# A two-layer diffusion block on one core: scan with held distances, gate rows spread over two stages, folded position transforms, another order at the expert entries

## The chip, the cores and the metric

The kernel runs on one core of a Trainium2 chip. The metric is the device time of one execution in microseconds (us). The engines are TensorE (PE in the profile, its weight loads PEld), VectorE (DVE), ScalarE (ACT), GpSimd (POOL) and SyncE (SP). Each has its own queue of instructions, and they wait for each other through semaphores. SBUF and PSUM addresses are laid out by hand: nearly every SBUF tensor is a view of one tensor `arena`, every PSUM tensor a view of `banks` (8 banks of 512 fp32 columns).

## The reference, cut to what matters

Two layers work on 512 latent tokens and 256 context tokens of width 1024. Layer 0 mixes tokens by Fourier groups and a state-space scan in both directions, layer 1 by attention. After each comes PEER: every token picks 16 of 16384 experts in each of 8 heads, and the rows `u` and `v` of those experts are gathered from memory.

```
fourier_mix: out = fft2(f, axes=(positions, channels), norm="ortho").real     # 4 groups of 128 channels
ssd_chunked: (chunks of 128 positions, 16 heads of 64 channels, 4 groups of 4 heads, state 128)
  seg    = a_cs[l] - a_cs[s];  decay = exp(where(l >= s, seg, -inf))
  y_diag = (cb * decay) @ xd;  y_off = (cc @ h_prev) * exp(a_cs)
  state  = state * exp(a_cs[last]) + bc.T @ (to_end * xd)
  each direction: context first (from a zero state), then the latent tokens from its final state
ssd_out:  rms_norm(y * silu(z), per group of 256 channels) * ssd_norm
merge:    concatenate([fourier_mix(f), ssd_out(y, z)]) @ w_out               # K = 512 + 1024
peer:     q = h @ wq; s = q . keys; 16 best of each side, 16 best of the sums -> experts, gates
          act = gelu(u[experts] . h) * softmax(gates);  out = sum act * v[experts]
```

## The kernel before, in words

The program is a row of stages, each a block with one hand-written instruction list per engine, so the order of the work is the order of the Python loops. Tokens lie in tiles of 128: four latent, two context.

**`project_stage`** multiplies by `w_in` in chunks of 512 columns that go through two slots (`RO`, two times `SLOT`). Twenty units of 128 output columns come first (4 Fourier, 16 convolved), then the step sizes `dt` (32 columns), which take a turn in the ring as chunk 5, then `z` in chunks 6 and 7 (L450). ScalarE copies the four Fourier units out.

**`fourier_stage`** does the channel transform (L623), then the position transform (L635): for each of 4 groups and each of latent and context, products of all 128-row tiles with tables of cosines and sines as wide as the sequence (512 or 256 columns).

**`ssd_stage`** has 48 steps: 2 directions, 6 chunks, 4 groups. In a step PE makes the scores `C.B` (L817), adds up in a PSUM bank a mask of large negative numbers (L820) and the cumulated decays of four heads (L823), then the four head products (L843), the product with the state (L845) and the state's update (L849), and a piece of a later layer's modulation (L133, in 40 of the 48 steps). ScalarE takes four `Exp` (L742), VectorE multiplies by the scores (L754) and does the sums for `y` and the state (L767 to L774), GpSimd scales the inputs (L802, L805). Both directions' states are cleared at the start.

**`gate_stage`** then gates all six tiles (L900), sums squares on ScalarE (L928), takes root and reciprocal (L932, L904), scales the rows (L910), turns them (L950) and copies them with the gain (L937 on ScalarE, four more pieces on VectorE).

**`peer_block`** is called for both layers and opens with the entry: per tile two halves of the output projection (L1545; 12 products of 512 columns each in layer 0, 8 in layer 1), norm and turn of the rows (L1555), then for the first heads of tile 0 the queries (L1594), scores (L1604), the choice of the experts on VectorE, softmax on ScalarE (L1742). Query weights `wq` and `keys` come through two slots by SP. Then a loop of POS positions of 4 experts: GpSimd issues the gathers (L1531, 1 MB each, `u` and `v` of one expert for 128 tokens) into 12 slots, VectorE makes the dot products with `u` (L1947), ScalarE a Gelu and four diagonals (L1804, L1812), PE the products with `v` (L1671), which free the slots. The slots lie where the projection's weights are: in layer 0 no gather starts before the last projection has been added (L1838); in layer 1 eight of twelve slots are free earlier. The number of heads chosen in the entry is `EARLY`, 4 in layer 0 and 2 in layer 1; later heads are chosen in the loop.

## Time and profile before

| | |
|---|---|
| median of 3 runs | 4521.0 us (4516.69 to 4523.26) |
| profiled execution | 4527.93 us, of which its span 4526.1 us |
| PE / DVE / ACT / POOL busy | 3097.1 / 2871.1 / 1085.6 / 1491.7 us |
| front and projections of layer 0 | to 364 us |
| Fourier stage | 364 to 411 us |
| scan | 411 to 597.3 us |
| gates | 597.3 to 626.8 us |
| entry of layer 0's PEER, then its gathers | 626.8 to 782.4, to about 2780 us |
| attention of layer 1 | about 2780 to 3110 us |
| entry of layer 1's PEER, then its gathers | 3110 to about 3220, to the end |

Stretches are read from the span's start. "Busy" counts an engine's instructions; a share of DMA of 1 means that all 16 DMA engines moved data all the time. An fp32 product appears as two records of PE, so a count of 24 stands for 12 products.

### The profile page before, as it was taken

Reading aid. Unit: us, or ns where it says so; the run is one execution under the profiler, and the core shown is the slowest. Engines: PE = TensorE matmul, PEld = TensorE weight load, DVE = VectorE, ACT = ScalarE, POOL = GpSimd, SP = SyncE. Lnnn points to the kernel's source line nnn. Section 1 sums busy time; section 2 is a strip of 40 time slices with the busy share of each in tenths; the row PEclk is TensorE's granted clock in tenths of the full one; section 3 lists DMA queues with packets and bytes.
Section 4 is the critical chain, followed back from the end, with each engine's and each line's share of the span. In section 5 each row is a group of like instructions: output and inputs, shape, how many; then the busy total and the mean of one; then the engine's idle time right before and its main releaser. Section 6 shows DMA issues by size and latency. Waiting matters only on the chain. (4 is left out here: it accounts for less than half of the span.)

```text
span 4526.1 us, 38384 instructions
## 1 busy us (share of the span) xinstructions
PE 3097.1 (68%) x12512; PEld 1370.6 (30%) x12512; DVE 2871.1 (63%) x6909; ACT 1085.6 (24%) x2958; POOL 1491.7 (33%) x1384
## 2 busy tenths in 40 slices
PE   7999979555665565655566565999766665555555
PEld 3645545322222222221222122565422222111111
DVE  1524745777778778775555554664788888555554
ACT  2121222222222222221122211463322222111111
POOL 0001300343443443444344442000344444444443
PEclk9999989787887887777788877999888777777777
DMA  4113731999999999999999996101999999999998
GB/s 167 39 38 124 251 127 58 420 420 415 411 418 414 412 416 410 415 414 422 419 420 421 419 421 283 38 1 37 381 419 420 413 414 405 422 422 421 422 421 348
DMA packets 229660, 1488.59 MB, mean 329 GB/s; under 512 B 25932, under 2 KB 31532, under 8 KB 59220
## 3 DMA queue, kind: packets, MB, share of 16 engines
q0 software_dynamic: 184320, 1342.26, 71.7%
q1 hardware_dynamic: 43764, 139.82, 8.5%
q10 hardware_dynamic: 1376, 4.06, 0.2%
q8 instruction: 100, 1.64, 0.1%
q14 instruction: 100, 0.82, 0.0%
HBM read 1483.76 MB, written 2.28 MB: 328 GB/s over the span
## 5 line engine op out<-in xcount | busy, mean ns | idle before, releaser
L1671 PE MATMUL banks<-arena 128*64 128x512 f32 x5120 | 1604.2, 787 | 1322.3 <-ACT arena L1812 1245.2
L1531 POOL DMA_INDIRECT arena<-experts,arena x1280 | 1419.8, 1109 | 2484.1 <-PE banks L1671 1601.0
L1947 DVE CUSTOM_DVE_ANT_0 arena<-arena 128x1024 f32<-128x1024 f32 x1280 | 1544.1, 1224 | 931.2 <-DMA arena<-experts,arena 912.0
L1671 PEld LDWEIGHTS banks<-arena 128*64 128x64 f32 x5120 | 445.8, 180 | 2389.7 <-ACT arena L1812 1398.1
L1804 ACT ACTIVATE arena<-arena 128x4 f32<-128x4 f32 x320 | 66.1, 206 | 2017.2 <-DVE arena L1947 1993.2
L1812 ACT ACTIVATE arena<-arena 128x64 f32<-128x64 f32 x1280 | 339.4, 335 | 28.3 <-DVE arena L1935 0.4
L1594 PE MATMUL banks<-arena 128*128 128x128 f32 (+2 forms) x1280 | 296.3, 386 | 4.7 <-DMA arena<-wq 2.9
L1594 PEld LDWEIGHTS banks<-arena 128*128 128x128 f32 x1280 | 205.5, 194 | 90.1 <-issue 22.1
L427 PE MATMUL banks<-arena 128*128 128x512 f32 (+1 forms) x640 | 210.3, 488 | 1.8 <-PEq L201 1.8
L1545 PE MATMUL banks<-arena 128*128 128x512 f32 x416 | 183.9, 599 | 2.3 <-PEq L891 1.5
L427 PEld LDWEIGHTS banks<-arena 128*128 128x128 f32 x640 | 121.2, 191 | 87.3 <-issue 79.7
L796 POOL MEMSET arena<- 128x2048 f32 x1 | 1.8, 1809 | 358.8 <-POOLq L610 358.8
L1804 ACT ACT_TABLE_LOAD x86 | 110.3, 1283 | 1.5
L1935 DVE TENSOR_TENSOR arena<-arena 128x512 f32<-128x512 f32 x160 | 109.8, 686 | 0.0
L1545 PEld LDWEIGHTS banks<-arena 128*128 128x128 f32 x416 | 78.5, 192 | 96.6 <-issue 96.5
L1947 DVE DVE_READ_ACCUMULATOR2_ANT arena<- 128x1 f32 x1280 | 105.6, 83 | 0.0
L1742 ACT ACTIVATE arena<-arena 128x16 f32<-128x16 f32 x80 | 17.3, 216 | 364.0 <-DVE arena L1887 364.0
L1742 ACT ACT_TABLE_LOAD x80 | 102.6, 1283 | 1.4
L1218 DVE TENSOR_REDUCE arena<-banks 128x1 f32<-128x768 f32 x64 | 61.2, 956 | 60.8 <-PE banks L1181 58.9
L1181 PE MATMUL banks<-arena 96*128 96x512 f32 (+1 forms) x256 | 98.5, 510 | 1.5 <-PEq L1016 1.5
L540 DVE TENSOR_SCALAR arena<-arena 128x772 f32<-128x772 f32 x16 | 10.9, 682 | 133.4 <-ACT arena L499 133.4
L450 PE MATMUL banks<-arena 128*128 128x512 f32 x192 | 85.0, 603 | 6.2 <-DMA arena<-l_w_in 6.2
(240 smaller groups left out, 3133.5 us busy)
## 6 DMA issues: line engine op xcount, KB each, us to landing
arena<-l_w_ada SPq DMA_DIRECT2D x48, 1024.0 KB, 4.9
arena<-wq SPq DMA_DIRECT2D x80, 512.0 KB
arena<-experts,arena POOLq DMA_INDIRECT x1280
arena<-l_w_in SPq DMA_DIRECT2D x7, 2048.0 KB, 8.9
arena<-l_w_out SPq DMA_DIRECT2D x4, 1536.0 KB, 12.7
arena<-keys SPq DMA_DIRECT2D x40, 128.0 KB
arena<-l_w_o SPq DMA_DIRECT2D x4, 1024.0 KB, 8.4
arena<-gates SPq DMA_DIRECT2D x6, 512.0 KB, 6.5
```

Of the source, the lines that this page charges most:

```text
L427: i = pe.matmul(o[:, a:b], wt[:, k, (u % 4) * P:(u % 4 + 1) * P], ht[:, k, a:b], start=(k == 0), stop=(k == KD - 1))
L450: i = pe.matmul(core["ps"][:, n % 4, :], ht[:, k, t * P:(t + 1) * P], wt[:, k, :], start=(k == 0), stop=(k == KD - 1))
L1181: i = pe.matmul(o[:, a:b], qt[0:QK, h, q * P:(q + 1) * P], kt[0:QK, h, a:b], start=True, stop=True)
L1531: pool.indirect_dma_start(slots[u % NS], None, tbl, bass.IndirectOffsetOnAxis(ap=expert[:, c % RING, k:k + 1], axis=0)).then_inc(land[u % ...
L1545: i = pe.matmul(core["ps"][:, c, :], lhs(k, t), wcols[c][:, k, :], start=(k == 0), stop=(k == K - 1))
L1594: i = pe.matmul(core["ps"][:, 2 + side, 0:len(g) * P], wq[:, side, k, :], ht[:, k, g[0] * P:(g[-1] + 1) * P], start=(k == 0), stop=(k == K ...
L1671: mm = pe.matmul(core["ps"][QS * j:QS * j + QS, c, :], diag[:, g % 2, k, :], v[:, D + c * 512:D + (c + 1) * 512], start=(g % (NB * PH) == ...
L1742: act.activation(raised, shifted, ACT.Exp, accum_out=total[:, 0:1]).then_inc(exd["sem"], up(exd))
L1804: act.activation(gel[:, s], dots[:, s], ACT.Gelu).then_inc(gl["sem"], up(gl))
L1812: ins = act.activation(diag[:, g % 2, j, :], gated[:, b // 2, b % 2 * BATCH + j, :], ACT.Copy, scale=gel[:, b * BATCH + j:b * BATCH + j + 1])
L1935: dve.tensor_tensor(gated[:, n % 2], ident2.unsqueeze(1).to_broadcast([P, TOPK // 2, QS]), bcast(gate[:, c % RING, n % 2 * 8:n % 2 * 8 + 8 ...
L1947: dve.tensor_tensor_reduce(u, u, rep[i // PH % 2][:, k % NQ, :], 1.0, 0.0, ALU.mult, ALU.add, dots[:, k:k + 1]).then_inc(dot["sem"], up(dot))
```

## The change

- Projection: the `dt` weights get a place of their own and are loaded at the start; chunks 6 and 7 come as the next in the ring. VectorE copies the Fourier units out, and writes sums and differences of the two halves of the positions.
- Fourier: from those sums the even outputs, from the differences the odd ones; tables have half the rows.
- Scan: ScalarE takes `Relu(-(x) + a)` as distance, held at zero outside the triangle, then one `Exp` over 512 columns; the triangle is multiplied into the scores instead of the mask product. Eight scalar-tensor-tensor instructions of 64 columns replace four wide ones. The first chunk of each direction has no product with the state, the last no update. In the last 20 steps, tiles 5 to 1 are multiplied by `zs` and their squares summed.
- Gates: `gate_stage` does tile 0 only; tiles 1 to 5 are scaled, turned and copied in the entry of layer 0. The first half of `w_out` is loaded at the end of the scan.
- Entries: `EARLY` is 2 in both layers; heads 2 to 5 are queried in the first positions of the loop. The choice of head 0 stands between the projections of tiles 1 and 2. In layer 1 the first dot products and diagonals come before the last tile's projection. Each softmax in the loop stands behind the diagonals of its position.

```diff
@@ project_stage
-    plan = [(c % 2, first[c], first[c]["base"]) if c < 2 else (c % 2, ring[c % 2], at(ring[c % 2], 16 * (c // 2)))
-            for c in range(8)]
+    use = {2: (0, 1), 3: (1, 1), 4: (0, 2), 6: (1, 2), 7: (0, 3)}
...
+            sp.dma_start(wdt, w[:, :, starts[5]:starts[5] + 2 * HEADS]).then_inc(dl["sem"], up(dl, 16))
...
+            for u in range(NF):
+                dve.wait_ge(mm["sem"], at(mm, u + 1))
+                o = pair(core, 2 * (u % 2))
+                for a, h in ((0, LAT // 2), (LAT, CTX // 2)):
+                    dve.tensor_copy(ft[:, u, a + h:a + 2 * h], o[:, a + h:a + 2 * h]).then_inc(fh["sem"], up(fh))
...
@@ fourier_stage
+                for odd in range(2):
+                    for t in range(tiles):
+                        for part in range(2):
+                            a = part * L + odd * H
+                            i = pe.matmul(core["ps"][:, 4 + n % 4, odd * H:(odd + 1) * H],
+                                          uv[:, first + odd * tiles + t, g * 256 + part * P:g * 256 + (part + 1) * P],
+                                          tb[:, t, a:a + H],
...
@@ ssd_stage
-                                       ACT.Exp, bias=NAC[:, t, c:c + 1])
-                i.then_inc(eo["sem"], up(eo))
+                                       ACT.Relu, bias=KAC[:, t, c:c + 1], scale=-1.0)
+                i.then_inc(dd["sem"], up(dd))
+                act.wait_ge(dd["sem"], at(dd, n + 1))
+                act.activation(E[:, n % 2, :], E[:, n % 2, :], ACT.Exp, scale=-1.0).then_inc(eo["sem"], up(eo))
+                if n - 3 in gated_at:
...
+                dve.tensor_tensor(CM[:, n % 2, :], core["ps"][:, 2 + n % 2, 0:P], tri[:, r, :],
+                                  ALU.mult).then_inc(cm["sem"], up(cm))
...
+                if not opening[n]:
+                    for h in range(HG):
+                        i = dve.scalar_tensor_tensor(
+                            out=part(yg, h), in0=part(core["ps"][:, 4 + n % 2, GW:2 * GW], h),
+                            scalar=EAC[:, t, c + h:c + h + 1], in1=part(yg, h), op0=ALU.mult, op1=ALU.add)
...
+                for j in range(2):
+                    if n - j in gated_at:
+                        gate(gated_at[n - j], j)
...
-                pe.matmul(core["ps"][:, n % 2, :].rearrange("p (h l) -> p h l", l=P), ident_bf,
-                          neg[:, r:r + 1, :].to_broadcast([P, HG, P]), start=True, stop=False)
...
+                if not opening[n]:
+                    i = pe.matmul(core["ps"][:, 4 + n % 2, GW:2 * GW], bct[:, SG + g, t * P:(t + 1) * P],
...
@@ peer_block
-    EARLY = tiles - 2
+    EARLY, AHEAD = 2, 6
...
+                if g + EARLY < AHEAD:
+                    for side in range(2):
+                        query(g + EARLY, side)
...
+                if layer == 1:
+                    gate_identity(0)
+                    dot_batch(0)
+                    gate_out(t, 0)
...
```

One step of the scan on TensorE, as it stood before (the names are told above).

```order
L817 MATMUL banks<-arena 128x128
L820 MATMUL banks<-arena 128x512
L823 MATMUL banks<-arena 128x512
L843 MATMUL banks<-arena 128x64 x4
L845 MATMUL banks<-arena 128x256
L849 MATMUL banks<-arena 128x256
L133 MATMUL banks<-arena 32x512 x4
```

The same step now: L884 scores, L887 decays, L901 heads, L904 product with the state, L909 its update, L132 modulation.

```order
L884 MATMUL banks<-arena 128x128
L887 MATMUL banks<-arena 128x512
L901 MATMUL banks<-arena 128x64 x4
L904 MATMUL banks<-arena 128x256
L909 MATMUL banks<-arena 128x256
L132 MATMUL banks<-arena 32x512 x4
```

The mask product is gone. VectorE's step before:

```order
L754 TENSOR_TENSOR arena<-arena,banks 128x512
L767 TENSOR_TENSOR arena<-banks,arena 128x256
L769 TENSOR_TENSOR arena<-arena,banks 128x256
L770 TENSOR_TENSOR arena<-arena 128x256
L773 TENSOR_TENSOR arena<-arena 128x256
L774 TENSOR_TENSOR arena<-arena,banks 128x256
```

VectorE's step now: L799 scores by triangle, L805 by decay, L821 `y` from the state, L829 the state, L835 `y` from the heads.

```order
L799 TENSOR_TENSOR arena<-banks,arena 128x128
L805 TENSOR_TENSOR arena<-arena 128x512
L821 SCALAR_TENSOR_TENSOR arena<-banks,arena 128x64 x4
L829 SCALAR_TENSOR_TENSOR arena<-arena,banks 128x64 x4
L835 TENSOR_TENSOR arena<-arena,banks 128x256
```

Six instructions became eleven shorter ones, and the wide product takes both inputs from SBUF. TensorE at layer 1's entry before, from the first projection to the first choice (L1569 spreads rows, L1580 spreads a choice):

```order
L1545 MATMUL banks<-arena 128x512 x24
L1555 MATMUL banks<-arena 128x128 x8
L1545 MATMUL banks<-arena 128x512 x8
L1594 MATMUL banks<-arena 128x128 x16
L1569 MATMUL banks<-arena 64x128 x32
L1545 MATMUL banks<-arena 128x512 x8
L1604 MATMUL banks<-arena 128x128 x2
L1555 MATMUL banks<-arena 128x128 x8
L1545 MATMUL banks<-arena 128x512 x8
L1594 MATMUL banks<-arena 128x128 x16
L1580 MATMUL banks<-arena 64x16 x4
```

The same stretch now: L1608 projection, L1629 turn, L1668 query, L1678 scores, L1643 spread of rows, L1654 spread of a choice.

```order
L1608 MATMUL banks<-arena 128x512 x24
L1629 MATMUL banks<-arena 128x128 x8
L1608 MATMUL banks<-arena 128x512 x2
L1668 MATMUL banks<-arena 128x128 x16
L1608 MATMUL banks<-arena 128x512
L1678 MATMUL banks<-arena 128x128 x2
L1608 MATMUL banks<-arena 128x512 x5
L1643 MATMUL banks<-arena 64x128 x16
L1608 MATMUL banks<-arena 128x512 x4
L1643 MATMUL banks<-arena 64x128 x16
L1654 MATMUL banks<-arena 64x16 x4
```

The scores of head 0 now follow 27 products of the projection rather than 40, and its choice is spread after 36 rather than 48. TensorE at the head of layer 0's entry now, where L1619 turns the gated rows of tiles 1 to 5:

```order
L1608 MATMUL banks<-arena 128x512 x12
L1619 MATMUL banks<-arena 128x128 x16
L1608 MATMUL banks<-arena 128x512 x12
L1619 MATMUL banks<-arena 128x128 x16
L1608 MATMUL banks<-arena 128x512 x6
L1619 MATMUL banks<-arena 128x128 x8
L1608 MATMUL banks<-arena 128x512 x6
L1629 MATMUL banks<-arena 128x128 x8
```

Before, this place held 36 products of L1545 and then the eight of L1555, with no turns of gated rows between them.

## Rows read from the trace of the kernel before

**Rows 1.** Busy time by stretch: length, PE, PEld, DVE, ACT, POOL, clock, DMA, GB/s.

```profile
411.00:597.30 186.30, 182.43 (x1108) 103.69 (x1108) 138.66 (x301) 55.79 (x193) 69.90 (x97) 0.99 0.67 234
597.30:626.80 29.50, 8.64 (x48) 7.15 (x49) 20.73 (x39) 18.58 (x74) 0.00 (x0) 0.62 0.60 214
626.80:782.40 155.60, 154.38 (x584) 83.30 (x585) 62.18 (x209) 30.36 (x69) 0.03 (x1) 0.99 0.15 49
782.40:2780.00 1997.60, 1189.04 (x4745) 456.95 (x4743) 1378.85 (x3386) 456.61 (x1331) 850.72 (x768) 0.80 1.01 416
...
3200.00:3210.00 10.00, 5.51 (x21) 3.61 (x21) 9.76 (x35) 6.15 (x14) 0.00 (x0) 0.50 0.68 277
3210.00:3220.00 10.00, 10.00 (x74) 5.10 (x72) 8.98 (x26) 3.03 (x8) 6.71 (x6) 0.94 0.62 216
```

**Rows 2.** Costliest groups of the page: the `z` projection.

```profile
L450 PE MATMUL banks<-arena 128*128 128x512 f32 x192 | 85.0, 603 | 6.2 <-DMA arena<-l_w_in 6.2
```

**Rows 3.** Timeline, TensorE in the Fourier stage: start, us, instruction.

```profile
375.53 34.61 PE L635 MATMUL banks<-arena 128*128 128x512 f32 x96 [0.88 <-DVE arena L645]
```

**Rows 4.** Timeline, TensorE in one step of the scan.

```profile
422.92 0.38 PE L820 MATMUL banks<-arena 128*128 128x512 bf16 x1
423.24 0.39 PE L823 MATMUL banks<-arena 24*128 24x512 bf16 x1
...
424.49 0.65 PE L845 MATMUL banks<-arena 128*128 128x256 f32 x2
...
424.98 0.59 PE L849 MATMUL banks<-arena 128*128 128x256 f32 x2
...
425.50 1.06 PE L133 MATMUL banks<-arena 128*32 128x512 f32 x8
```

**Rows 5.** Groups by shape, VectorE in the scan: busy, mean ns, idle before.

```profile
L773 DVE TENSOR_TENSOR arena<-arena 128x256 f32<-128x256 f32 x48 | 33.6, 700 | 1.6
L754 DVE TENSOR_TENSOR arena<-arena,banks 128x512 f32<-128x512 f32 x48 | 33.0, 687 | 39.8 <-ACT arena L742 39.4 <-issue 0.3
L770 DVE TENSOR_TENSOR arena<-arena 128x256 f32<-128x256 f32 x48 | 20.4, 425 | 0.0
```

**Rows 6.** The same on GpSimd.

```profile
L805 POOL TENSOR_TENSOR arena<-arena 128x256 f32<-128x256 f32 x48 | 38.9, 810 | 3.8
```

**Rows 7.** Timeline, short instructions on VectorE in layer 0's entry.

```profile
776.69 0.17 DVE L1895 TENSOR_SCALAR arena<-arena 128x16 uint32<-128x16 uint32 x1
776.78 0.17 DVE L1897 TENSOR_SCALAR arena<-arena 128x16 uint32<-128x16 uint32 x1
```

**Rows 8.** Timeline, gate stage.

```profile
597.68 6.90 DVE L900 TENSOR_TENSOR arena<-arena 128x1024 f32<-128x1024 f32 x6 [0.33 <-PEq L704]
...
609.64 1.28 ACT L932 ACT_TABLE_LOAD   x1
...
623.64 1.68 PE L950 MATMUL banks<-arena 128*128 128x128 f32 x8 [1.08 <-DVE arena L910]
625.36 1.14 ACT L937 ACTIVATE arena<-banks,arena 128x128 f32<-128x128 f32 x4 [1.62 <-PE banks L950]
```

**Rows 9.** Timeline, TensorE in layer 0's entry.

```profile
659.77 1.04 PE L1555 MATMUL banks<-arena 128*128 128x128 f32 x8
...
779.81 3.73 PE L1594 MATMUL banks<-arena 128*128 128x128 f32 x32
```

**Rows 10.** Page, DMA issues: count, KB each.

```profile
arena<-wq SPq DMA_DIRECT2D x80, 512.0 KB
...
arena<-keys SPq DMA_DIRECT2D x40, 128.0 KB
```

**Rows 11.** Timeline, GpSimd in layer 1's entry.

```profile
3167.60 0.94 POOL L1531 DMA_INDIRECT arena<-experts,arena  x1 [399.13 <-DVE arena L1923]
...
3211.77 0.94 POOL L1531 DMA_INDIRECT arena<-experts,arena  x1 [24.68 <-PE banks L1671]
```

**Rows 12.** Chain of waits in layer 1's entry: start, us, what.

```profile
3186.46 11.92 DMA arena<-wq
```

## Prediction before the run

> **What bounds the kernel now.** I read the busy times by stretch first [rows 1]. The reader should see two kinds of stretch. In the gathers of layer 0 the DMA share is 1.01 for 1997.6 us at 416 GB/s, while TensorE, VectorE and GpSimd are busy 60, 69 and 43%: 768 gathers at 2.60 us each. There only bytes cost time, and a faster engine buys nothing. In front of both gather loops the DMA engines are nearly idle: the layer 0 entry has a share of 0.15 and TensorE busy 154.38 of 155.60 us, the scan has TensorE busy 182.43 of 186.30. So a microsecond taken from the projections, the Fourier stage, the scan, the gates or an entry moves all gathers forward, and one taken inside the loops does not count. The gate stage is a third case: TensorE does 8.64 of 29.50 us there, and the time is a chain of VectorE, ScalarE and TensorE [rows 1, 8]. Last, at layer 1's entry the DMA share falls to 0.68 and 0.62 in two slices of 10 us [rows 1], because GpSimd stands 24.68 us until the first products with `v` free a slot [rows 11].
>
> The sum is made against the profiled execution, 4527.9 us. The median of the runs is 6.9 us lower, and I take that off at the end.
>
> **Projection: −8.** The `z` products wait 6.2 us for their weights [rows 2], since `dt` holds a slot of the ring. With `dt` in its own place, chunk 6 takes its slot two chunks sooner, and this wait goes. I add 2 us because I expect the products behind the wait to start at half the clock, as the gate stage shows after idle time (0.62 granted on average) [rows 1]. Bounds: 6 to 8. The Fourier copies become six VectorE instructions a unit; a unit gives TensorE eight products in two bank halves, far longer than six instructions of at most 0.43 us [rows 5], so I cost them at nothing; uncovered they would be 4 × 2.5 = 10.
>
> **Fourier positions: −17.** Same number of products, half the columns: 34.61 us [rows 3] become 17.3. VectorE's copies have as many elements as before, written in strides of two; at twice their price the last one costs 0.4 more. Bounds −14 to −17.5.
>
> **Scan: −17.** TensorE sets the pace. From start to start the mask product takes 423.24 − 422.92 = 0.32 us, the product with the state 0.49, its update 0.52 [rows 4]. Of TensorE's 182.4 us [rows 1], 48 × 0.32 = 15.4 go, and the 8 opening steps save 8 × 0.49 = 3.9, the 8 closing ones 8 × 0.52 = 4.2: 158.9. I keep the 3.9 us of waits that there are, and add a table load between `Relu` and `Exp` at the first step, 1.28 [rows 8]: 164.
>
> Does VectorE keep up? Its wide product costs 0.69 [rows 5]. A 64-column instruction is not in the trace. Between 0.17 us at 16 columns [rows 7] and 0.425 at 256 [rows 5] it would take 0.22, and as short ones start 0.09 apart at 0.17 each [rows 7], they overlap by 0.08: 0.14 from start to start (bounds 0.09 and 0.22). Eight are 1.1. With the triangle product (128 columns, about 0.29) and the last addition (0.41, as its like at 256 columns), a step is 0.29 + 0.69 + 1.1 + 0.41 = 2.5 us, against TensorE's 182.4/48 − 0.32 = 3.5 in a full step. ScalarE does four `Exp` in 55.8/48 = 1.16 now [rows 1]; one more over 512 columns, bounded by one and by four of them, 0.29 to 1.16, leaves it under 2.4. So both hide, except in the last 20 steps, where five times two gate products of 512 columns (0.69 each) bring one step in four to 3.9, and ScalarE's squares (1.8 a tile) delay decays: 5 × 0.6 = 3. With about 2 for the tail after the last product the stage is 164 + 5 = 169 of 186.3. Bounds: −21 (no loss at all) to +5 (short ones at 0.25 and the wide product at 1.3).
>
> On the wide product a row and a rule meet. L773 and L770 have the same shape, but 0.700 against 0.425; L773 stands beside GpSimd's L805, which takes 0.810 [rows 5, 6]. So meeting costs about 0.28 here, and the wide product, which now reads two SBUF inputs, may take up to 1.1. At 1.1 a step is 2.9 and still hidden. The Trainium skill, "SBUF — State Buffer", section "SBUF: two separate sides", calls the port pair of the two engines an exclusive lock, which an operation with two SBUF inputs takes against a GpSimd operation that reads SBUF, so that the other "fully blocks". By it the wide product would be up to a whole L805 late, 1.5; the trace so far shows a stretch of a third of that.
>
> **Gates: −21.** Tile 0 stays: 0.33 to start, one product 6.90/6 = 1.15, squares (609.64 − 598.83)/6 = 1.8, the table load 1.28, two roots, levels and a reciprocal 0.8, scaling 1.15, turns 1.68, copies 1.14 [rows 8], less 0.5 of overlap: 8.8 of 29.5. The weights of the output projection now start in the scan's last steps, so they are not late. Bounds −18 to −22.
>
> **Layer 0's entry: −4.** Two heads' queries leave the path: 2 × 3.73 = 7.5 [rows 9], with them their scores, 8 records at 0.117 = 0.9. Five tiles of turned gate rows come in, 40 records at 0.117 = 4.7. Scaling and copying those rows on VectorE and ScalarE lies beside the projection (62.18 and 30.36 busy of 155.6 [rows 1]). Bounds −6 to +3, the second if the projection waits for a copy in each tile (5 × 1.4).
>
> **Layer 0's gathers: +6.** Only two heads, not four, are queried before the last projection, and two slots of weights bring one more; so the weights of two heads now come beside the gathers. A head has two loads of 512 KB and one of 128 KB [rows 10], 1.18 MB; 2.36 MB at 416 GB/s are 5.7 us. Bounds 0 to 8. Softmax behind the diagonals costs nothing while DMA is full.
>
> **Layer 1's entry: −13.** Head 0's choice is spread after 36 products, not 48; 12 × 2 × 0.443 (85.0/192 [rows 2]) = 10.6 us, and a turn less is in front: the first gather comes 11 to 16 us before 3167.6 [rows 11]. Eight slots are free then; 8 × 2.6 = 21 us, landed by 3177. Four more come when the last projection is done, about 3182 as now, and land by 3182 + 4 × 2.6 = 3192. Dot products and diagonals of position 0 are made by then, so the first slots come free by 3186 to 3188, and the DMA goes on without a break. Before, the thirteenth gather came at 3211.8 [rows 11]. The gain is at most 3211.8 − 3192 = 19.6; from it I take 5.7 for two heads' weights that used the idle DMA, and 1 for a stall. Bounds −3 to −18.
>
> **Sum.** −8 − 17 − 17 − 21 − 4 + 6 − 13 = −74: 4454 for the profiled execution, 4447 on the scale of the median.
>
> **Rivals.**
> - VectorE sets the scan's pace. Every step has GpSimd's two products against two more VectorE operations with SBUF inputs. With the wide product at 1.3 and short ones at 0.23 a step takes 0.29 + 1.3 + 0.41 + 8 × 0.23 = 3.84, 48 of them 184: the scan gains 2, and the total is 4462. For it: the lengthened L773 [rows 5]; against it: VectorE had 47 us idle, and its stretch was 0.28, not 0.6. Chance 0.18.
> - At layer 1's entry another wait takes the place of the slots. The load of query weights took 11.92 us beside gathers [rows 12]; with gathers running earlier, more loads are slow, and TensorE waits for them in the first positions, where it frees slots late. If all 13 go, 4460. Against it: head 1 is chosen already, so 32 gathers are supplied, 83 us. Chance 0.12.
> - Slower: with two heads ahead in layer 0, not four, a late choice holds GpSimd back. To end slower the loops must lose over 83 us (74 and 9 for the bound), 1.7 us in each of 48 heads' 41.6 us. It decides where VectorE, 69% busy [rows 1], is over 100% in a head; it would need 13 us more work, and the change moves none into the loop but four queries' answers. Time 4530 or more. Chance 0.03.
> - Better: no loss in the scan (−21), the gathers' weights hidden (0 to −2) and the entry at −18: 4433. Chance 0.06.
>
> **How the numbers follow.** The forecast has the remaining 0.61, with its own range of 4439 to 4456. The range of 8 in 10 reaches from 4434, the better case, to 4474, where both middle rivals meet (4447 + 15 + 13 = 4475). A difference of 0.2%, 9 us, is what a measurement of this kernel tells from none. All cases but the slower one are over 40 us faster; same gets 0.02 for half of what lies between, faster 0.95, slower 0.03.
>
> **What would show it.** Right: no idle time in front of the `z` products; the position transform at 17 us; the scan near 169 with TensorE over 92% busy; the gate stage under 10; a first gather of layer 0 about 67 us earlier, hence near 715; layer 1's DMA share at 1 from 3182 − 61 on. Wrong: short instructions at 0.2 or more from start to start, TensorE waiting for VectorE in the scan, a DMA share under 1 in either loop, or a wait for query weights at layer 1.

## The result, and the profile after

The changed kernel takes 4480.6 us (median of 4 runs, 4479.9 to 4490.55), the kernel before 4522.1 in the same session: a ratio of 0.991, 95% interval 0.990 to 0.992. The forecast was 4447 with a range of 4434 to 4474, so the direction was right and the gain little more than half of it. The profiled executions are 4527.9 and 4479.9 us, 48 apart against 74 forecast. The medians are 41.5 apart; the profiled execution of before lay 5.8 above its median (6.9 above that of the three runs that the forecast went by) and that of after 0.7 below, and no run here explains that.

Where the 48 us come from, by stage, in the profiled executions:

| term | forecast | measured | how |
|---|---|---|---|
| projection | −8 | −10.5 | ends at 353.5, was 364.0 |
| Fourier positions | −17 | −17.1 | stage of 29.9, was 47.0 |
| scan | −17 | −9.1 | 177.2, was 186.3 |
| gates | −21 | −20.4 | 9.1, was 29.5 |
| layer 0's entry | −4 | −5.0 | 150.6, was 155.6 |
| layer 0's gathers | +6 | +18.9 | first gather to attention 2059.7, was 2040.8 |
| layer 1's entry and gathers | −13 | −4.8 | the rest |

(Attention's first product starts at 2823.16 in the kernel before and at 2779.96 after. The section on time before put that border at about 2780. Of the forecast's figures only the 2.60 us of a gather was read from it; the DMA share is still 1.00 from 2760 to 2780 us and 0.17 in the 20 us behind, so that reading stands.)

The same view as [rows 1], of the kernel after, first by stage, then four slices of 10 us at the two openings:

```profile
383.40:560.60 177.20, 169.41 (x1028) 99.48 (x1028) 132.58 (x463) 94.21 (x281) 74.35 (x96) 0.96 0.75 259
560.60:569.70 9.10, 1.97 (x8) 1.58 (x9) 4.29 (x10) 4.55 (x15) 0.00 (x0) 0.50 1.03 379
569.70:720.30 150.60, 147.84 (x520) 75.71 (x520) 57.02 (x161) 30.50 (x74) 0.04 (x1) 0.99 0.11 37
720.30:2780.00 2059.70, 1288.11 (x4921) 493.83 (x4921) 1404.95 (x3483) 472.57 (x1367) 881.93 (x768) 0.79 0.99 407
...
770.00:780.00 10.00, 9.77 (x88) 6.96 (x86) 5.24 (x19) 2.21 (x9) 4.45 (x4) 0.91 0.62 214
800.00:810.00 10.00, 10.00 (x76) 7.54 (x72) 3.90 (x8) 1.83 (x8) 3.74 (x4) 0.87 0.48 172
3128.00:3138.00 10.00, 9.43 (x36) 4.57 (x35) 8.40 (x21) 4.66 (x9) 0.00 (x0) 1.00 0.61 256
3188.00:3198.00 10.00, 6.98 (x49) 5.10 (x50) 5.75 (x12) 5.68 (x13) 0.62 (x1) 0.81 0.63 258
```

The reader should see a DMA share of 0.62 and 0.48 at 50 and 80 us after layer 0's first gather, where the kernel before never fell below 1. Summed over fifteen slices of 10 us from 10 us after the first gather, the idle DMA time ("idle 0" below) is 12.5 us after and 0 before; the like sum of layer 1 ("idle 1", from 5 us after its first gather) is 13.7 after and 7.1 before.

The parts that came as forecast: the `z` products no longer wait (against [rows 2]; by line, same columns), and the position transform has half its time (against [rows 3]).

```profile
L454 PE MATMUL banks<-arena 128*128 128x512 f32 x192 | 83.2, 593 | 0.0
```

```profile
365.00 17.62 PE L652 MATMUL banks<-arena 128*128 128x256 f32 x96 [0.88 <-DVE arena L662]
```

Now the opening of layer 0's loop. TensorE's timeline of after; L1771 are the products with `v`, L1668 the query of head 2:

```profile
747.79 5.41 PE L1771 MATMUL banks<-arena 128*64 128x512 f32 x16 [29.93 <-ACT arena L1931]
753.13 3.84 PE L1668 MATMUL banks<-arena 128*128 128x128 f32 x32
...
766.97 6.06 PE L1771 MATMUL banks<-arena 128*64 128x512 f32 x16 [8.21 <-ACT arena L1931]
...
779.67 3.60 PE L1771 MATMUL banks<-arena 128*64 128x512 f32 x16
...
791.20 3.78 PE L1668 MATMUL banks<-arena 128*128 128x128 f32 x16 [5.36 <-DMA arena<-wq]
```

The same place of the kernel before, with its first gather:

```profile
782.37 1.11 POOL L1531 DMA_INDIRECT arena<-experts,arena  x1 [191.44 <-DVE arena L1838]
...
807.58 5.69 PE L1671 MATMUL banks<-arena 128*64 128x512 f32 x16 [6.66 <-ACT arena L1812]
815.19 3.65 PE L1671 MATMUL banks<-arena 128*64 128x512 f32 x16
```

Before, the second products follow the first by 7.6 us, after by 19.2; four gathers land in 10.4. Counted from the first gather, the first products start at 25.2 us before and 27.5 after, the second at 32.8 and 46.7. The fourth products, at 802.35, stand behind a query that waits 5.36 us for its weights. ScalarE's timeline of after shows what the second products wait for (L1812 root of the last tile's norm, L1831 answer of head 2, L1849 its softmax, L1931 diagonals):

```profile
744.87 0.20 ACT L1812 ACTIVATE arena<-arena 128x1 f32<-128x1 f32 x1 [24.36 <-DVE arena L1978]
...
746.68 1.06 ACT L1931 ACTIVATE arena<-arena 128x64 f32<-128x64 f32 x4
755.22 0.28 ACT L1831 ACTIVATE arena<-banks 128x128 f32<-128x128 f32 x1 [7.48 <-PE banks L1668]
...
763.93 0.22 ACT L1849 ACTIVATE arena<-arena 128x16 f32<-128x16 f32 x1 [2.33 <-DVE arena L2023]
...
765.85 1.06 ACT L1931 ACTIVATE arena<-arena 128x64 f32<-128x64 f32 x4
```

Two things delay the products: the first diagonals stand behind a root that waits 24.36 us, for VectorE does that norm after eight dot products; and the second diagonals stand behind the answer, the choice and the softmax of a head whose query comes only after the first products. GpSimd's gathers, first of layer 0, then of layer 1 (against [rows 11]):

```profile
720.26 1.11 POOL L1591 DMA_INDIRECT arena<-experts,arena  x1 [167.17 <-DVE arena L1974]
...
751.74 0.94 POOL L1591 DMA_INDIRECT arena<-experts,arena  x1 [16.09 <-PE banks L1771]
...
771.42 1.65 POOL L1591 DMA_INDIRECT arena<-experts,arena  x1 [15.01 <-PE banks L1771]
...
3108.19 0.94 POOL L1591 DMA_INDIRECT arena<-experts,arena  x1 [381.05 <-DVE arena L2059]
...
3140.38 0.94 POOL L1591 DMA_INDIRECT arena<-experts,arena  x1 [22.48 <-PE banks L1608]
...
3164.14 1.64 POOL L1591 DMA_INDIRECT arena<-experts,arena  x1 [12.76 <-PE banks L1771]
```

In layer 1 the first gather comes 16.2 us earlier, counted from attention's first product, as forecast. GpSimd then stands 22.48 us for the last projection and 12.76 for the second products.

### The profile page after: what moved, and what is told of

Read it like the earlier page. It is cut to its first block and busy times, and to the rows that moved or that the text cites. A ratio compares the mean times of both kernels' runs of the same rounds, so it can differ in the third digit from the quotient of the medians.

```text
span 4478.1 us, 38467 instructions
## 1 busy us (share of the span) xinstructions
PE 3146.3 (70%) x12432; PEld 1378.7 (31%) x12432; DVE 2863.0 (64%) x7092; ACT 1119.2 (25%) x3004; POOL 1548.2 (35%) x1383
## 5 line engine op out<-in xcount | busy, mean ns | idle before, releaser
L1771 PE MATMUL banks<-arena 128*64 128x512 f32 x5120 | 1684.0, 819 | 1234.7 <-ACT arena L1931 1165.3
L1591 POOL DMA_INDIRECT arena<-experts,arena x1280 | 1471.9, 1150 | 2419.4 <-PE banks L1771 1572.2
L1771 PEld LDWEIGHTS banks<-arena 128*64 128x64 f32 x5120 | 462.6, 187 | 2359.3 <-ACT arena L1931 1347.5
L1931 ACT ACTIVATE arena<-arena 128x64 f32<-128x64 f32 x1280 | 340.5, 336 | 37.2 <-DVE arena L2071 0.8
L1668 PE MATMUL banks<-arena 128*128 128x128 f32 (+2 forms) x1280 | 296.4, 387 | 12.4 <-DMA arena<-wq 11.8
L1668 PEld LDWEIGHTS banks<-arena 128*128 128x128 f32 x1280 | 204.4, 194 | 103.3 <-issue 24.0
L869 POOL TENSOR_TENSOR arena<-arena 128x256 f32<-128x256 f32 x48 | 41.1, 856 | 423.8 <-POOLq L624 332.3
L1608 PE MATMUL banks<-arena 128*128 128x512 f32 x416 | 185.5, 600 | 2.3 <-PEq L952 1.5
L1608 PEld LDWEIGHTS banks<-arena 128*128 128x128 f32 x416 | 77.9, 192 | 92.4 <-issue 92.3
L776 ACT ACTIVATE arena<-banks,arena 128x128 f32<-128x128 f32 x192 | 54.7, 367 | 106.0 <-PE banks L887 106.0
L1849 ACT ACTIVATE arena<-arena 128x16 f32<-128x16 f32 x80 | 17.3, 216 | 248.6 <-DVE arena L2023 248.6
## 6 DMA issues: line engine op xcount, KB each, us to landing
arena<-experts,arena POOLq DMA_INDIRECT x1280, 17.6
```

What stands on the lines that cost most here:

```text
L1591: pool.indirect_dma_start(slots[u % NS], None, tbl, bass.IndirectOffsetOnAxis(ap=expert[:, c % RING, k:k + 1], axis=0)).then_inc(land[u % ...
L1608: i = pe.matmul(core["ps"][:, c, :], lhs(k, t), wcols[c][:, k, :], start=(k == 0), stop=(k == K - 1))
L1668: i = pe.matmul(core["ps"][:, 2 + side, 0:len(g) * P], wq[:, side, k, :], ht[:, k, g[0] * P:(g[-1] + 1) * P], start=(k == 0), stop=(k == K ...
L1771: mm = pe.matmul(core["ps"][QS * j:QS * j + QS, c, :], diag[:, g % 2, k, :], v[:, D + c * 512:D + (c + 1) * 512], start=(g % (NB * PH) == ...
L1849: act.activation(raised, shifted, ACT.Exp, accum_out=total[:, 0:1]).then_inc(exd["sem"], up(exd))
L1931: ins = act.activation(diag[:, g % 2, j, :], gated[:, b // 2, b % 2 * BATCH + j, :], ACT.Copy, scale=gel[:, b * BATCH + j:b * BATCH + j + 1])
```

## Experiments

All start from the changed kernel; the code is cut to what matters. "Theory A" and the other names are those of the expectations. The kernel before took 4522.1, 4527.0, 4518.5, 4524.8 and 4527.6 us in the sessions (its median, or its one run), so spans of different sessions compare to some 9 us; the ratio to before takes that out in part, and idle time and intervals within a run do not depend on it. "Stretch 0" runs from layer 0's first gather to attention's first product, "stretch 1" from layer 1's first gather to the end. In the third, eighth and eleventh runs, which leave the openings alone, they are 2058.2 to 2061.0 and 1370.3 to 1371.8; in the seventh, ninth and tenth, which share one order, they differ by up to 4 us.

| run | span | ratio to before | idle 0 | idle 1 | stretch 0 | stretch 1 |
|---|---|---|---|---|---|---|
| kernel before | 4526.1 | 1 | 0 | 7.1 | 2040.8 | 1358.5 |
| changed kernel | 4478.1 | 0.991 | 12.5 | 13.7 | 2059.7 | 1369.9 |
| first, head 2 earlier | 4482.7 | 0.9915 | 13.8 | 18.1 | 2061.4 | 1374.1 |
| second, short weights | 4476.9 | 0.989 | 17.6 | 18.4 | 2059.8 | 1366.8 |
| fourth, four heads in entry | 4481.1 | 0.990 | 11.8 | 15.5 | 2054.1 | 1370.0 |
| fifth, norm earlier | 4475.6 | 0.991 | 3.8 | 18.7 | 2049.8 | 1376.6 |
| sixth, both | 4465.1 | 0.989 | 2.2 | 16.3 | 2047.4 | 1370.1 |
| seventh, and diagonals first | 4451.7 | 0.986 | 0 | 8.0 | 2043.1 | 1360.9 |
| ninth, and the scan's edits | 4452.4 | 0.984 | 0 | 8.9 | 2041.8 | 1363.3 |
| tenth, the seventh again | 4458.9 | 0.985 | 0.2 | 8.9 | 2045.5 | 1363.1 |
| twelfth, diagonals first alone | 4462.6 | 0.986 | 7.0 | 8.2 | 2054.2 | 1360.6 |

**Head 2 earlier.**

```diff
 # TensorE, ahead of the loop; ScalarE the same with answer
+            for side in range(2):
+                query(EARLY, side)
+            for side in range(2):
+                scores(EARLY, side)
...
-                        query(g + EARLY, side)
+                        query(g + EARLY + 1, side)
```

> Both layers: query, scores and answer of head 2 stand ahead of the first products with v, and each of heads 3 to 5 one position earlier in the list than the changed kernel has them; nothing else differs. Theory A (the gathers starve at the opening of each loop because products, query, answer, choice, softmax and diagonals of one position form one chain of about 20 us, while four gathers land in 10): the idle DMA time in the first 120 us of layer 0's gathers falls from 12.5 us to under 5, in layer 1 from about 14 to under 8, and the time falls by 10 to 16 us. Theory B (TensorE waits for query weights that load beside the gathers): idle DMA time stays within 2 us of 12.5 and 14, time within 3 us.

Measured: ratio 0.9915 (0.9898 to 0.9932), idle time not lower. Theory A alone failed its forecast. ScalarE's timeline says why:

```profile
748.87 0.20 ACT L1816 ACTIVATE arena<-arena 128x1 f32<-128x1 f32 x1 [27.79 <-DVE arena L1983]
```

The root of the last tile's norm holds ScalarE, so the answer of head 2, moved behind it, gained nothing, and the first Gelu came later still.

**Short weights.**

```diff
-                sp.dma_start(wq[:, side], wq_d[:, 2 * events[e][0] + side]
+                k1 = 1 if 2 <= e < AHEAD else KD
+                sp.dma_start(wq[:, side, 0:k1], wq_d[:, 2 * events[e][0] + side, 0:k1]
```

> The loads of the query weights of heads 2 to 5 bring only one eighth of the bytes (so those queries multiply by what lay there); order unchanged. Theory A: the chain stays, idle DMA time at the opening of layer 0's gathers stays at 10 us or more, since the bytes that are missing only make the slots land sooner; the waits of TensorE for these weights (some 11.8 us in all) go; the time falls by at most 8 us. Theory B: idle DMA time falls under 4 us in each opening, and the time falls by 17 us or more (7.3 MB fewer at 420 GB/s are 17 us, with no idle time put in their place).

Measured: a span 1.2 us shorter, by the ratio some 8, and more idle time, not less. The second products still wait for ScalarE as long as before:

```profile
769.23 5.88 PE L1772 MATMUL banks<-arena 128*64 128x512 f32 x16 [8.21 <-ACT arena L1932]
...
791.45 3.78 PE L1669 MATMUL banks<-arena 128*128 128x128 f32 x16 [4.11 <-DMA arena<-wq]
```

Theory B's forecast failed: the bytes are not what starves the gathers, for of the 17 us of bytes that went most came back as idle DMA. The waits for query weights did not go, as had been expected, but fell from 11.8 us to 7.7 in all; so this run does not tell what these waits cost.

**Decays first in the scan.**

```diff
-                pe.matmul(core["ps"][:, 2 + n % 2, 0:P], bct[:, g, t * P:(t + 1) * P],
-                          bct[:, SG + g, t * P:(t + 1) * P], start=True, stop=True)
...
-                          start=True, stop=True).then_inc(fr["sem"], up(fr))
+                          start=True, stop=True)
+                pe.matmul(core["ps"][:, 2 + n % 2, 0:P], bct[:, g, t * P:(t + 1) * P],
+                          bct[:, SG + g, t * P:(t + 1) * P], start=True, stop=True).then_inc(fr["sem"], up(fr))
```

> In each step of the scan the product of the decays stands ahead of that of the scores. Theory C (the mask product that was removed hid the weight load of the product behind it, so that only 0.22 of its 0.32 us came free): a full step falls from 3.68 to about 3.58 us, the scan by 4 to 5 us. Rival D (a chain through ScalarE and VectorE sets the 3.68): it stays within 0.02, or grows where VectorE gets the scores later.

Measured: intervals between steps of 3.49 and 3.86 in turn, 3.06 instead of 3.25 in the opening chunks. The scan from first to last head product is 169.7 us, 168.3 in the changed kernel, where theory C expected 4 to 5 less. TensorE's own pace would be 3.49, and VectorE holds it in every other step; the eighth run tests that. VectorE's and GpSimd's timelines of this run (L805 the wide product, L869 GpSimd's first):

```profile
443.64 1.13 DVE L805 TENSOR_TENSOR arena<-arena 128x512 f32<-128x512 f32 x1 [1.10 <-ACT arena L780]
447.13 0.69 DVE L805 TENSOR_TENSOR arena<-arena 128x512 f32<-128x512 f32 x1 [0.29 <-ACT arena L780]
```

```profile
443.61 0.61 POOL L869 TENSOR_TENSOR arena<-arena 128x256 f32<-128x256 f32 x1 [1.97 <-PE banks L909]
...
447.47 0.82 POOL L869 TENSOR_TENSOR arena<-arena 128x256 f32<-128x256 f32 x1 [2.23 <-PE banks L909]
```

At 443.61 GpSimd starts first and keeps its 0.61, while the wide product takes 0.44 longer; at 447.13 VectorE starts first and keeps its 0.69, while GpSimd takes 0.21 longer.

**Four heads in layer 0's entry.**

```diff
-    EARLY, AHEAD = 2, 6
+    EARLY, AHEAD = (4, 6) if layer == 0 else (2, 6)
 # tiles 4 and 5: query and scores of heads 2 and 3 between the projections
```

> Layer 0 alone: four heads are queried and chosen in the entry, as in the kernel before, two in the first positions of the loop. Theory A: the first gather comes 9 to 10 us later (two queries and scores at 4.7 us on TensorE), idle DMA time at the opening falls from 12.5 to under 4, two heads' weights (5.7 us) leave the loop; attention starts 3 to 7 us earlier than in the changed kernel. If the choice is not what starves the gathers: the idle time stays over 9 and attention starts 2 to 5 us later.

Measured: the first gather at 732.3, 12 us later, idle time 11.8. From first gather to layer 1's first gather 2378.8, 2387.9 in the changed kernel: 9.1 won, 12 lost. Stretch 0 is 5.6 shorter, close to the 5.7 by which the prediction priced two heads' weights, and the idle time stays. How many heads are chosen in the entry does not decide the idle time; ScalarE still meets the root of the norm (17.78 us) and then an answer in each position.

**Norm earlier.**

```diff
 # VectorE, ahead of gate_identity(0); turn and columns ahead of the loop too
+            norm_rows(tiles - 1)
...
-                if g == 0:
-                    norm_rows(tiles - 1)
```

> Both layers: the last tile's norm, turn and column copies stand ahead of the first position of the loop; the changed kernel has the norm on VectorE behind eight dot products, and ScalarE's root of it ahead of the first Gelu. Queries as in the changed kernel. Theory E (in the first run the earlier query gained nothing because ScalarE stood 27.8 us at that root, so that the first products wait for eight gathers, not four): in layer 0 the first products with v start about 10 us earlier, at some 18 us after the first gather, not 27.5; idle DMA time at the opening falls from 12.5 to 4 to 8 us, as the chain of the next positions stays. If the chain alone decides (theory A): first products earlier, but idle time within 2 us of 12.5.

Measured: first products 16.8 us after the first gather (27.5 in the changed kernel), idle 0 from 12.5 to 3.8, where theory E had 4 to 8. From layer 0's first gather to layer 1's 10.3 us are won, but idle 1 rose to 18.7, which was not traced, and the time as a whole is the changed kernel's by the ratio.

**Norm and head 2 earlier.** The edits of the first and the fifth run together.

> The former and, as in the first run, head 2 queried ahead of the first products, heads 3 to 5 one position earlier. Theory E with A: idle DMA time at the opening of layer 0 under 3 us, in layer 1 under 8 us (from 13.7), span 12 to 18 us under that of the changed kernel. If weights beside gathers decide (theory B): idle time stays over 9 us in both.

Measured: idle 0 of 2.2 and a span 13 us shorter (11 by the ratio), as expected; idle 1 of 16.3 missed its 8.

**And the diagonals first.**

```diff
 # ScalarE, against the sixth run
+                if g == 0:
+                    diagonals(1)
                 if half_at(g) and half_at(g)[1] == 0:
                     softmax(half_at(g)[0])
+                if g + EARLY + 1 < AHEAD:
+                    answer(g + EARLY + 1)
```

> The former, and on ScalarE the diagonals of position 1 and each softmax stand ahead of the answer of the next head. Theory A: the second products start 3 to 6 us earlier than in the former, idle time a further 0 to 3 us lower. Rival: no difference, as TensorE's queries (3.8 us) fill the time.

Measured: idle 0 gone, idle 1 at 8.0, span 26.4 us shorter than the changed kernel (some 25 by the ratio). TensorE's timeline at layer 0's opening, and the busy times of the first 60 us:

```profile
739.31 6.02 PE L1776 MATMUL banks<-arena 128*64 128x512 f32 x16 [16.63 <-ACT arena L1934]
754.03 0.89 PE L1678 MATMUL banks<-arena 128*128 128x128 f32 x4 [4.93 <-ACT arena L1834]
754.85 5.09 PE L1776 MATMUL banks<-arena 128*64 128x512 f32 x16
```

```profile
720.00:780.00 60.00, 33.03 (x209) 20.89 (x209) 39.34 (x110) 14.47 (x41) 27.04 (x24) 0.81 1.00 407
```

The second products come 15.5 us behind the first. They no longer wait for diagonals, but stand in TensorE's queue behind scores that wait 4.93 us for ScalarE's answer; that left them 1.5 us earlier than in the sixth run, counted from the first gather, not the 3 to 6 expected. The DMA share is 1.00 where the changed kernel had 0.62 in a slice. The 3 us at most that were expected for layer 0's idle time fit (2.2 to 0); what had not been expected is layer 1, where the idle time halved.

**The mask in PSUM.**

```diff
-                dve.tensor_tensor(CM[:, n % 2, :], core["ps"][:, 2 + n % 2, 0:P], tri[:, r, :],
+                cmb = core["ps"][:, 2 + n % 2:3 + n % 2, 0:P]
+                dve.tensor_tensor(cmb[:, 0, :], cmb[:, 0, :], tri[:, r, :],
```

> Scan alone: decays ahead of the scores as in the third run, and the triangle is multiplied into the scores in place, in PSUM, so that the wide product has one SBUF input. Theory F (with decays first, TensorE could do 3.49 us a step, and in every other step the wide product meets GpSimd, takes 1.1 instead of 0.69 us and delays the state's addition): the wide product's mean falls from 0.87 to 0.70, all full steps take 3.49, the scan is 5 to 8 us shorter than in the changed kernel. Rival D: steps still alternate between 3.49 and 3.86, since the eight short instructions are what is late.

Measured: full steps at 3.49, up to 3.58 beside the gates. The wide product by line, in the third run (L805) and in this one (L806):

```profile
L805 DVE TENSOR_TENSOR arena<-arena 128x512 f32<-128x512 f32 x48 | 42.0, 874 | 34.1 <-ACT arena L780 33.1
```

```profile
L806 DVE TENSOR_TENSOR arena<-arena,banks 128x512 f32<-128x512 f32 x48 | 33.0, 688 | 36.3 <-ACT arena L780 35.1
```

Theory F holds for the steps. Yet the scan from first to last head product is 166.4 us, 1.9 shorter and not 5 to 8: two steps of 6.54 and 5.43 appear, the first of them at a wait for modulation weights. After that wait TensorE runs at its lower clock, so that eight head products take 1.81 us, 1.00 in the steps around. These two steps cost 5.0 us over two of 3.49, so without them the gain would be an estimated 6.9; the ninth run, with the same edit, does not have them.

```profile
531.02 1.84 PE L132 MATMUL banks<-arena 128*32 128x512 f32 x8 [1.73 <-DMA arena<-l_w_ada]
...
533.91 1.81 PE L902 MATMUL banks<-arena 128*128 128x64 f32 x8
```

**Openings and scan together.** The edits of the seventh and eighth runs, and `act.activation(..., ACT.Exp)` on one word in the Fourier stage.

> The seventh run's openings, the eighth's scan, and one Exp on ScalarE in the Fourier stage, so that its table is there when the scan begins. If the parts add: 26 us under the changed kernel for the openings, 2 to 4 for the scan's steps (its two steps that waited for modulation weights stay), 1.3 to 2 for the table at its start: a ratio to the kernel before of 0.984 to 0.986. If the scan now waits for the weights' DMA: 0.985 to 0.987, and the scan within 1 us of the changed kernel's.

Measured: ratio 0.9839 (0.9825 to 0.9852), median 4452.6. The first head product came 1.3 us earlier in the scan, as meant, but TensorE then stayed at its lower clock of 1.2 GHz (granted 0.50) to about 404 us. The same slice of the changed kernel and of this run:

```profile
394.00:399.00 5.00, 5.00 (x38) 2.69 (x37) 1.96 (x6) 3.26 (x10) 2.01 (x3) 1.00 0.88 290
```

```profile
394.00:399.00 5.00, 5.00 (x21) 2.83 (x20) 1.74 (x4) 1.77 (x5) 1.23 (x2) 0.50 0.65 215
```

From first to last head product the scan takes 166.7 us, 166.4 in the eighth run: against that run the low clock lengthens the first three intervals by some 5 us, as much as the two long steps did that are absent here. So the preloaded table gave nothing in this run. Why the clock stayed low is open.

**The seventh run's kernel, timed.**

> The seventh run's kernel once more, timed: a ratio to the kernel before of 0.984 to 0.987, against 0.991 of the changed kernel, if its 26 us come from the order at the openings; within 0.990 to 0.992 if the one run was a lucky one.

Measured: ratio 0.9854 (0.9840 to 0.9867), median 4459.0, against 0.991 of the changed kernel; the intervals do not touch.

**No gates in the scan.**

```diff
-    gated_at = {n: steps[n][1] for n in range(SG * TT + SG - 1, NS - 1, SG)}
+    gated_at = {}
```

> The changed kernel without the gate products and squares of tiles 1 to 5 in the scan (these tiles are left ungated). Theory G (they cost VectorE and ScalarE time that shows in the last steps): the last three intervals of the scan fall from 3.58, 3.66, 2.72 to about 3.0, 2.7, 2.4, the scan by 2 to 4 us. Rival: they lie beside TensorE, and the scan changes by less than 1 us.

Measured: the last three intervals are 2.89, 2.89, 2.71 (3.58, 3.66, 2.72 with gates), 1.5 us less. But the scan as a whole is 0.8 shorter, because two steps now wait for modulation weights, as one does in the eighth run; together they are 1.5 us over the pace of 3.68.

```profile
533.74 1.06 PE L132 MATMUL banks<-arena 128*32 128x512 f32 x8 [0.41 <-DMA arena<-l_w_ada]
538.49 1.06 PE L132 MATMUL banks<-arena 128*32 128x512 f32 x8 [1.00 <-DMA arena<-l_w_ada]
```

**Diagonals first alone.**

```diff
 # ScalarE
-                if layer == 0 or g:
+                if (layer == 0 or g) and g != 1:
                     diagonals(g)
+                if g == 0:
+                    diagonals(1)
                 if g + EARLY < AHEAD:
                     answer(g + EARLY)
```

> The changed kernel with one move: on ScalarE the diagonals of position 1 stand ahead of the answer of head 2 (all queries and the norm as in the changed kernel). Theory A with E: the second products of layer 0 start at some 38 us after the first gather instead of 46.7, so idle DMA time at the opening falls from 12.5 to 7 to 10 us, less than with all three moves (0). If this order alone is what starves the gathers: under 3 us.

Measured: second products 40.5 us after the first gather, idle 0 of 7.0, idle 1 of 8.2, span 15.5 us shorter. Of the 18 us of idle time that the three moves take from both openings this one call takes 11, and in layer 1 all. Its stretches are 5.5 and 9.3 us shorter than the changed kernel's, 14.8 of the 15.5; with all three moves the seventh run has 16.6 and 9.0. What idle time stays in layer 0 lies mostly where the third products come, and in front of them TensorE waits 2.85 and 3.67 us for query weights.

## Why the prediction was wrong

**The step that failed first** is "Layer 0's gathers: +6", with its premise that "only bytes cost time" inside the loops. That holds once twelve gathers are in flight and slots come back as fast as gathers land; it does not hold for the first four positions. I had put the loss of a late choice into the slower rival as a mechanism of all 48 heads, and asked only whether the engines' total work would fit. What decides is the length of one chain through four engines: products, query, answer, choice, softmax, diagonals, next products: 19.2 us for four slots that DMA fills in 10.4. Sixteen gathers last 16 × 2.60 = 41.6 us from the first; the second products, which free the next four slots, start at 46.7 in the changed kernel, at 32.8 in the kernel before and at 35.1 in the seventh run. The late root is not what the change lost, for the first products were nearly as late before (25.2 against 27.5); moving the norm forward, in the fifth run, gives the chain a start that the kernel before did not have either. The seventh run, with the norm, head 2 and the diagonals moved, takes the 12.5 us of idle time to 0, and its stretch 0 to 2043.1.

The other 6.4 of the 18.9 are near the term as it was forecast (5.7), and the fourth run's 5.6 agrees. But where the idle time is gone, stretch 0 is 1 to 5 us over that of the kernel before, not 6; so the split between idle time and bytes holds to some 4 us only.

The step from the profiled execution to the median failed too: 6.9 us were taken off, but the changed kernel's profiled execution lies 0.7 under its median. That is 7.6 of the 34 us by which the median misses 4447.

**"The DMA goes on without a break"** in layer 1 failed for the same reason. The first gather came as early as forecast and the thirteenth some 5 us after the last projection, as forecast; but 13.7 us of idle DMA time follow the first gather, not the one break of 5 and a stall of 1. About 8 of it is the wait for the last projection, larger than the 5 of the forecast and still there in the seventh run; the rest is the chain. In its terms: the first gather gained 16.2 us, and stretch 1 lost 11.4 of them, 2 to 5 with the openings in the other order (seventh, ninth, tenth and twelfth runs).

**The scan** was forecast at 169 and took 177.2. The mechanism was right: TensorE sets the pace. Two terms were mis-sized. The mask product was worth 0.22 us a step, not 0.32 (3.68 against 3.90 from step to step), that is some 4.6 us in all. TensorE's timeline of before, with what [rows 4] leaves out (PEld is a weight load), then of after:

```profile
422.60 0.49 PE L817 MATMUL banks<-arena 128*128 128x128 f32 x2
422.81 0.10 PEld L820 LDWEIGHTS banks<-arena 128*128 128x128 bf16 x1
```

```profile
442.86 0.49 PE L884 MATMUL banks<-arena 128*128 128x128 f32 x2
443.27 0.09 PEld L887 LDWEIGHTS banks<-arena 24*128 24x128 bf16 x1
443.28 0.39 PE L887 MATMUL banks<-arena 24*128 24x512 bf16 x1
443.59 1.10 PE L901 MATMUL banks<-arena 128*128 128x64 f32 x8
```

L884 to L887 takes 0.42; with the mask between them, L817 to L820 took 0.32, and L820 to L823, a product of L887's shape, another 0.32 [rows 4]. The weight load of the mask, L820, began 0.11 ahead of its product; that of L887 begins only 0.01 ahead, so here it is not covered. Putting the decays first brings 3.49, so it is the order of the two.

Most of the other 3.6 is in the closing steps, forecast to save 4.2. The four of the first direction saved 0.43 each. The last three intervals of the scan grew from 8.28 to 9.96 us:

```profile
553.70 1.97 PE L901 MATMUL banks<-arena 128*128 128x64 f32 x8 [1.53 <-DVE arena L805]
```

There TensorE waits for VectorE's wide product, and from this wait to the scan's end its granted clock is 0.50; in the kernel before it was 1.00 until the last product. The gates alone are not the reason: they cost 1.5 of it, where the forecast had 3 for them, and without them TensorE still waits 0.76 there, still falls to 0.50, and the intervals are 8.49.

VectorE's prices, by line in the scan after, against [rows 5]:

```profile
L805 DVE TENSOR_TENSOR arena<-arena 128x512 f32<-128x512 f32 x48 | 36.4, 758 | 37.7 <-ACT arena L780 37.2
L821 DVE SCALAR_TENSOR_TENSOR arena<-banks,arena 128x64 f32<-128x64 f32 x160 | 34.1, 275 | 1.8 <-PE banks L904 1.8
L829 DVE SCALAR_TENSOR_TENSOR arena<-arena,banks 128x64 f32<-128x64 f32 x128 | 27.1, 274 | 0.0
```

A short instruction costs 0.19 from start to start: 34.1/40 = 0.853 for four, less the full 0.275 of the last, leaves three starts in 0.578. I had taken 0.14 from a wait-free pair of another kind, and 0.22 as the upper bound. VectorE still had 37.7 us of waits for ScalarE, so the first rival (VectorE sets the pace) did not come true here. Its mechanism is real one step further: the third run shows it as soon as TensorE asks for 3.49. The Trainium skill, "SBUF — State Buffer", section "SBUF: two separate sides", says that whichever operation starts first holds the shared ports while the other blocks. The trace of the third run agrees on who is late: the one that starts first keeps its time, the second takes 0.44 or 0.21 us longer. It is not held up for quite all that is left of the first, which is 0.58 and 0.35 in these rows. With one input in PSUM the wide product takes 0.688 again.

**Right:** the projection's wait (which gave 2.5 more than its 8; that was not traced further), the Fourier stage, the gates and layer 0's entry, together −53.0 against −50. The second rival (a wait for query weights) is not settled. Such a wait came, of 5.36 us in layer 0 and of 5.16 in layer 1, each ahead of the fourth products, in whose slice the DMA share is 0.48 and 0.63. The bytes are not the cause, for the second run removed most of them and the idle time grew; but 7.7 of the 11.8 us of waits stayed in it. In the seventh run a wait of 3.57 us remains and the idle time is 0. So the wait is one more link of the chain; what it costs by itself is not shown. Two of the prediction's own signs of being wrong thus came: this wait in layer 1, and a DMA share under 1 in both loops.

## What to carry to other kernels

Inside a loop bound by DMA, work costs nothing only when the buffers in flight last longer than the longest chain from a landing to the freeing of its buffer; at the opening, write that chain down engine by engine and compare it with the time in which the buffers land. An in-order queue is part of it: a root or an answer put ahead of the instruction that frees buffers delays the buffers by all that it waits for. When a product is removed from a queue of products, its neighbour's weight load may have lain under it: read the intervals, not the removed duration.

## What the runs showed of the hardware

- In layer 0's opening, 30 us without products left TensorE at its lower clock: sixteen records of L1771 took 5.41 us (granted 0.50 in the 7.8 us before them, 0.67 over them), 3.60 at full clock.
- At the scan's start, the ninth run, with a 1.9 us wait, stayed at 0.50 granted for some 15 us of products; the changed kernel and the third, seventh and eighth runs, with 3.2 us, for about 5. The cause is open.
- A VectorE product of 512 columns with two SBUF inputs took 0.69 alone and up to 1.13 beside a GpSimd product that started first (third run); with one input in PSUM, 0.69 in all 48 steps (eighth run).
